# A tighter slot schedule for the heads of two attention stages

### What is the reference?

```python
def _even_mixer(h, w_in, ...):
    aq, ak, av, bq, bk, bv, iq, ik, iw = _split_cols(h @ w_in, EVEN_SIZES)
    aq = _rms_norm(aq.reshape(b, s, A_HEADS, 2, HEAD_DIM), qn_a)      # ak, bq, bk likewise
    ya = _diff_attention(aq, ak, av, lam, _alibi_slopes(A_HEADS))
    ya = _rms_norm(ya, subln_a) * (1.0 - lam_init)
    topk = min(TOPK_MAX, s // 4)
    yb = _dsa_attention(bq, bk, bv, iq, ik, iw, _alibi_slopes(B_HEADS), topk)
    return jnp.concatenate([ya.reshape(b, s, -1), yb.reshape(b, s, -1)], axis=-1)

def _odd_mixer(h, w_in, qn_c, kn_c, sinks):
    q, k, v = _split_cols(h @ w_in, ODD_SIZES)
    q = _rms_norm(q.reshape(b, s, C_HEADS, HEAD_DIM), qn_c)           # k likewise
    return _swa_sink_attention(q, k, v, sinks, _alibi_slopes(C_HEADS))

def second_block(x, ...):
    for l in range(DEPTH):
        ...
        x = x + g1 * (y @ w_out[l])          # y: the mixer's output
        h = _rms_norm(x, norm_ffn[l]) * (1.0 + sc2) + sh2
        x = x + g2 * _swiglu(h, ffn_gate[l], ffn_up[l], ffn_down[l])
```

### Which lines change?

The normalization of a projected tile runs one tile earlier on each engine: the matmul with `bones` in slot 2m+2 in place of 2m+4, the product on VectorE in slot 2m+3 in place of 2m+5, the key's gain on ScalarE in slot 2m+4 in place of 2m+6. Nearly all heads start two slots earlier; in the even stage the second differential head moves ahead of the first pair with a selection (slot 24 in place of 30), which moves from 26 to 28. The columns' order changes with it. The first pass over `oute` takes its input blocks in their natural order, and so its slots.

```diff
--- before.py
+++ after.py
@@ -44,8 +44,8 @@
 
 
 DILATED = (0, 6, 2, 8, 4, 10, 1, 7, 3, 9, 5, 11, 12, 14, 16, 13, 15, 17)
-EVEN = (17, 18, 19, 20, 22, 21, 4, 0, 16, 12, 8, 5, 1, 13, 9, 6, 2, 14, 7, 3, 15, 10, 11)
-ODD = (8, 0, 1, 2, 10, 3, 9, 4, 5, 6, 7, 11)
+EVEN = (17, 18, 19, 20, 21, 22, 4, 0, 8, 5, 1, 16, 12, 9, 13, 6, 2, 14, 7, 3, 15, 10, 11)
+ODD = (8, 0, 1, 10, 2, 3, 9, 4, 5, 6, 7, 11)
 
 CONV_DVE = (0, 1)
 CONV_PE = tuple(j for j in range(KD) if j not in CONV_DVE)
@@ -71,7 +71,7 @@
     Product("mixd", 18, KD, 2, double=(12, 14, 16), banks=(0, 1, 2, 3)),
     Product("outd", 8, 6, 2, (0, 2, 4, 1, 3, 5), banks=(0, 1, 2, 3)),
     Product("gu1", 44, KD, 3, banks=(0, 1, 2, 3, 4, 5)), Product("dn1", 8, KF, 3, banks=(0, 1, 2, 3, 4, 5)),
-    Product("mixe", 23, KD, 2, banks=(0, 1, 2)), Product("oute", 8, KD, 3, (0, 1, 4, 5, 2, 6, 3, 7), banks=(0, 1, 2)),
+    Product("mixe", 23, KD, 2, banks=(0, 1, 2)), Product("oute", 8, KD, 3, banks=(0, 1, 2)),
     Product("gu2", 44, KD, 3, banks=(0, 1, 2, 3, 4, 5)), Product("dn2", 8, KF, 3, banks=(0, 1, 2, 3, 4, 5)),
     Product("mixo", 12, KD, 2, banks=(0, 1, 2)), Product("outo", 8, KD, 3, banks=(0, 1, 2)),
     Product("gu3", 44, KD, 3, banks=(0, 1, 2, 3, 4, 5)), Product("dn3", 8, KF, 3, banks=(0, 1, 2, 3, 4, 5)),
@@ -215,11 +215,11 @@
 
 AFTER_E = by_slot(
     [(3, "const", 0), (13, "gain", 0)] + [(13 + k, "index", k) for k in range(4)] + [(17 + k, "top", k) for k in range(8)]
-    + [(25, "pick", 0)] + differ(0, 20, 24) + sparse(0, 26) + differ(1, 30, 34) + sparse(1, 32) + differ(2, 38, 46)
-    + sparse(2, 40, 4, 8) + differ(3, 44, 49) + sparse(3, 46))
+    + [(25, "pick", 0)] + differ(0, 18, 22) + differ(1, 24, 29) + sparse(0, 28) + sparse(1, 32) + differ(2, 36, 45)
+    + sparse(2, 38, 4, 6) + differ(3, 42, 48) + sparse(3, 44))
 AFTER_O = by_slot(
-    [(3, "const", 0)] + attend(0, 8) + attend(1, 10) + attend(2, 12) + attend(3, 16) + attend(4, 20, (4, 5), 7)
-    + attend(5, 22) + attend(6, 24, (3, 4), 5) + attend(7, 26, (3, 3), 4))
+    [(3, "const", 0)] + attend(0, 6) + attend(1, 8) + attend(2, 12) + attend(3, 14) + attend(4, 18, (4, 5), 7)
+    + attend(5, 20, (3, 4), 5) + attend(6, 22, (3, 3), 4) + attend(7, 24, (3, 3), 4))
 
 
 NORM_SET = (1, 1, 0, 0, 1, 1, 0, 0)
@@ -674,7 +674,7 @@
 
             def project(tiles, s):
 
-                m = (s - 4) // 2
+                m = (s - 2) // 2
                 if s % 2 or not 0 <= m < len(tiles.kind) or tiles.kind[m] == "plain":
                     return
                 n = tiles.bank[m]
@@ -780,7 +780,7 @@
                         pe.wait_ge(S.b7, BANK7_E["sweigh", kt - 4])
 
                 product("mixe", HH[NORM_SET[4]], HL[NORM_SET[4]], T + 2, norm_ready(4), **slotted(slot))
-                product("oute", HH[YE_SET], HL[YE_SET], T, ready, None, lambda kt: slot(46 + PROD["oute"].order.index(kt)))
+                product("oute", HH[YE_SET], HL[YE_SET], T, ready, None, lambda kt: slot(46 + kt))
 
             def odd():
                 def step(what, hp):
@@ -1021,13 +1021,13 @@
             def project(tiles, name, s, gain, outs):
 
                 k = tiles.kind
-                m = (s - 6) // 2
+                m = (s - 4) // 2
                 if s % 2 == 0 and 0 <= m < len(k) and k[m] == "key":
                     ac.wait_ge(S.kr, tiles.no[m] + 1)
                     for rs, o in outs(m):
                         ins = ac.e.activation(o, TM[m % 6][rs, :], ACT.Copy, scale=gain(m)[rs, :])
                     ac.then_inc(ins, S.kc)
-                m = (s - 4) // 2
+                m = (s - 2) // 2
                 if s % 2 == 0 and 0 <= m < len(k) and k[m] != "plain":
                     ac.wait_ge(S.bon, tiles.bank[m] + 1)
                     if k[m] == "value":
@@ -1123,7 +1123,7 @@
 
                 for s in range(46):
                     slot(s)
-                residual("oute", 5, lambda kt: slot(46 + PROD["oute"].order.index(kt)))
+                residual("oute", 5, lambda kt: slot(46 + kt))
 
             def odd():
                 def outs(m):
@@ -1515,7 +1515,7 @@
 
             def project(tiles, s, out_of):
 
-                m, k = (s - 5) // 2, tiles.kind
+                m, k = (s - 3) // 2, tiles.kind
                 if s % 2 and 0 <= m < len(k) and k[m] in ("query", "key"):
                     t, b, q = TM[m % 6], bcol[m % 6], TQ[tiles.norm[m] % 3]
                     dv.wait_ge(S.qex, tiles.norm[m] + 1)
@@ -1650,7 +1650,7 @@
 
                 for s in range(46):
                     slot(s)
-                residual("oute", 5, lambda nt: mod(0, 2, nt), ALU.mult, lambda kt: slot(46 + PROD["oute"].order.index(kt)))
+                residual("oute", 5, lambda nt: mod(0, 2, nt), ALU.mult, lambda kt: slot(46 + kt))
 
             def odd():
                 def step(what, hp):
```

### What does the profiler show before the change?

One profiled execution on the slowest core, in us unless ns is written; L12 is line 12 of the kernel. 1 busy time (PEld: TensorE's weight loads), 2 busy tenths in 40 slices (PEclk: granted clock), 3 DMA queues, 4 the chain that ended last, 5 costly groups with the idle time before them and its releaser, 6 DMA issues.

```text
span 1310.6 us, 24770 instructions
## 1 busy us (share of the span) xinstructions
PE 1210.4 (92%) x9796; PEld 1152.6 (88%) x9796; DVE 960.3 (73%) x1853; ACT 653.4 (50%) x1142; POOL 108.7 (8%) x106
## 2 busy tenths in 40 slices
PE   4978899999998999999978788999989879999999
PEld 4957899999987999999967678999989767999999
DVE  5966598878776888878886658888875555766653
ACT  5326554445446544445555664544444765545431
POOL 2001100002000200004000112000011112100000
PEclk9999899999999999999998989999999989999999
DMA  7487688877853678787633325887865422555552
GB/s 275 142 210 92 225 301 261 252 265 265 271 179 123 196 262 263 236 276 249 219 110 103 103 91 177 272 255 252 275 230 184 133 89 83 191 179 186 184 193 65
DMA packets 81126, 259.36 MB, mean 198 GB/s; under 512 B 8904, under 2 KB 20424, under 8 KB 81012
## 3 DMA queue, kind: packets, MB, share of 16 engines
q1 hardware_dynamic: 81012, 257.79, 62.1%
HBM read 252.68 MB, written 5.08 MB: 197 GB/s over the span
## 4 chain that ended last, share of the span: by engine, by line
PE 68%; DVE 18%; ACT 6%; issue 4%; DMA 1%; POOL 1%; DVEq 0%; ACTq 0%
PE ps L521 61%; DVE wlo L1188 6%; DVE aacc L1194 2%; DVE CV L1194 1%; PE ps L582 1%; DVE X L1194 1%; DMA raw<-wall 1%; ACT HH L840 1%; ACT oS L840 1%; PE ps L617 1%; ACT eS L840 1%; PE ps L613 1%; PE ps L612 1%; PE ps L621 1%; DVE tn L1191 1%
## 5 line engine op out<-in xcount | busy, mean ns | idle before, releaser
L521 PE MATMUL ps<-HH,whi 128*128 128x256 f32 (+1 forms) x2152 | 625.7, 291 | 32.9 <-DVE wlo L1188 13.9
L521 PE MATMUL ps<-HH,wlo 128*128 128x256 f32 (+1 forms) x2152 | 615.3, 286 | 0.0
L521 PE MATMUL ps<-HL,whi 128*128 128x256 f32 (+1 forms) x2152 | 615.0, 286 | 0.0
L840 ACT ACTIVATE whi<-raw 128x1024 fp32r<-128x1024 f32 x363 | 381.0, 1056 | 333.3 <-PE ps L521 328.0
L1188 DVE TENSOR_TENSOR wlo<-raw,whi 128x1024 fp32r<-128x1024 f32 x363 | 444.2, 1228 | 37.2 <-ACT whi L840 36.7
L521 PEld LDWEIGHTS ps<-HH,whi 128*128 128x128 f32 x2152 | 415.7, 193 | 51.7 <-issue 22.4
L521 PEld LDWEIGHTS ps<-HL,whi 128*128 128x128 f32 x2152 | 415.6, 193 | 0.4
L521 PEld LDWEIGHTS ps<-HH,wlo 128*128 128x128 f32 x2152 | 415.4, 193 | 0.0
L521 PE MATMUL ps<-GH,whi 128*128 128x256 f32 x704 | 198.2, 282 | 0.6 <-DVE bcol L1414 0.5
L521 PE MATMUL ps<-GL,whi 128*128 128x256 f32 x704 | 197.5, 281 | 0.0
L521 PE MATMUL ps<-GH,wlo 128*128 128x256 f32 x704 | 197.5, 280 | 0.0
(11 more groups left out here) (207 smaller groups left out, 984.7 us busy)
## 6 DMA issues: line engine op xcount, KB each, us to landing
raw<-wall SPq DMA_DIRECT2D x363, 512.0 KB, 4.3
araw<-ada SPq DMA_DIRECT2D x96, 512.0 KB, 4.7
UR<-uscr SPq DMA_DIRECT2D x24, 142.0 KB, 3.3
scratch<-bvec SPq DMA_DIRECT2D x1, 3072.0 KB
oBB<-kbias SPq DMA_DIRECT2D x16, 192.0 KB, 2.5
aTB<-scratch SPq DMA_DIRECT2D x12, 128.0 KB, 2.4
X<-x_in SPq DMA_DIRECT2D x2, 512.0 KB, 5.9
out<-X SPq DMA_DIRECT2D x8, 128.0 KB, 3.1
```

Of the source, the lines that this page charges most:

```text
L521: ins = pe.e.matmul(o, l, r, start=(kt == p.order[0] and i == 0), stop=(kt == p.order[-1] and i == 2))
L840: ac.then_inc(ac.e.activation(o, i, func, **kw), sem)
```

### What were the times without the change?

| | us |
|---|---|
| median of 3 runs | 1310.7 (1308.67 to 1311.96) |
| the profiled execution | 1311.96, its span 1310.6 |
| TensorE matmul busy | 1210.4 (92%) |
| VectorE busy | 960.3 (73%) |
| ScalarE busy | 653.4 (50%) |
| GpSimd busy | 108.7 (8%) |

### What did the forecast say?

The prediction took the lockstep of one head's chain with the projection's slots to bind both attention stages, with TensorE partly idle. Minus 5.5 plus 1.4, about minus 4 us, gave 1306.5 us, range 1299 to 1315.

### Faster or slower?

Slower: a run takes 0.85% more time than it did.

The changed kernel takes 1321.62 us (1318.02 to 1321.99) against 1309.68 us of the kernel before in the same comparison (1307.47 to 1311.96): a ratio of 1.0085, with a 95% interval of 1.0059 to 1.0110. It is slower by some 11.9 us by the medians. The forecast was 1306.5 us, so it missed in direction as well as in size. The profiled execution took 1320.58 us, its span is 1319.2 us.

The account below looks back on a forecast made before the run.

Parts of the forecast that it names:

- starting the heads earlier: Both attention stages: heads start 2.88 us earlier, 2.54 us of it given back by later steps; gain a few tenths.
- the idle time in the two tails: Tails of both attention stages: transposes stand less often right at their scaling, so 2 to 3 us less idle in each.
- 5.5 us of gain: Both attention stages: the forecast's whole saving, from earlier heads and less idle time in the tails, before the 1.4 us cost.
- the earlier sums: Sum-of-squares matmul half a tile after its tile's end: the wait at the odd stage's start grows by about 1.4 us.
- The forecast's other side: Most of thirty non-plain tiles find VectorE in a weight split, each stalling TensorE 0.3 us more: 9 us, about 1315; slower 0.26.
- The forecast's rival: Weight splits on VectorE stall TensorE 0.3 us more at most of thirty tiles: 9 us against 5.5, about 1315; slower 0.26.

### Why was the prediction wrong?

**The cause.** The kernel became 11.9 us (0.85%) slower, and the largest part of the loss that the runs can place is the packing: in the odd stage the transposes and weightings of head pairs 5 and 6 (of 0 to 7) were moved up by a slot, so that more of them share one with the last pair's exponential. The odd stage changed in full and the even one left alone is 0.47% slower (0.28 to 0.66); the same with the last heads spaced as before differs from the old kernel by 0.06% (-0.10 to 0.21). The packing alone, put on the old kernel, costs 0.33% (0.16 to 0.49), 4.4 us by the medians, and taking it out of the changed kernel brings the loss from 0.85 to 0.52%, some 5 us. So the packing is 0.33 to 0.41%, a little under half of the loss; the rest is not placed as clearly.

**How the packing costs.** ScalarE's list is strictly in order. In the slot in which it starts the last pair's exponential, the old spacing has one weighting (pair 4) and two transposes (pair 5's second, pair 6's first) ahead of it; the change has two weightings (pairs 4 and 5) and both transposes of pair 6. In the changed kernel the last pair's scores start at 1085.17 us on TensorE; ScalarE then does this (timeline of ScalarE: start, us, line, operation, and in brackets how long it sat idle before, and for whom):

```profile
1089.88 0.38 ACT L840 ACTIVATE HH<-ps 128x256 fp32r<-128x256 f32 x1 [2.16 <-PE ps L622]
1091.71 0.39 ACT L840 ACTIVATE HH<-ps 128x256 fp32r<-128x256 f32 x1 [1.45 <-PE ps L622]
1092.16 0.49 ACT L840 ACTIVATE oP<-ps 128x384 f32<-128x384 f32 x1
1093.29 0.49 ACT L840 ACTIVATE oP<-ps 128x384 f32<-128x384 f32 x1 [0.64 <-PE ps L617]
1093.68 0.39 ACT L840 ACTIVATE oS<-oS,oST 128x128 f32<-128x128 f32 x1
...
1100.20 0.49 ACT L840 ACTIVATE oP<-ps 128x384 f32<-128x384 f32 x1 [4.31 <-PE ps L617]
```

Two weighted results (HH) and two transposes (oP) stand ahead of the exponential (oS), three of them with a wait for TensorE, so it starts 8.5 us after its scores. Behind it only one short result is left (HH at 1095.52 us): ScalarE sits idle for 4.31 us until the next transpose. With the odd stage changed but its tail spaced, where the scores start at 1085.82 us:

```profile
1088.88 0.38 ACT L840 ACTIVATE HH<-ps 128x256 fp32r<-128x256 f32 x1 [0.22 <-PE ps L622]
1089.34 0.49 ACT L840 ACTIVATE oP<-ps 128x384 f32<-128x384 f32 x1
1090.53 0.49 ACT L840 ACTIVATE oP<-ps 128x384 f32<-128x384 f32 x1 [0.70 <-PE ps L617]
1090.92 0.39 ACT L840 ACTIVATE oS<-oS,oST 128x128 f32<-128x128 f32 x1
...
1093.03 0.48 ACT L840 ACTIVATE oP<-ps 128x384 f32<-128x384 f32 x1
```

One weighting and two copies stand ahead of the exponential, it starts 5.1 us after its scores, and pair 6's second transpose and weighting are left to fill the time behind it. The delay varies with what comes ahead: it was 7.4 us in the changed kernel with only its tail spaced, 5.8 us in the old kernel and 6.9 us there with the packing. TensorE shows the other side of it. Its timeline at the last pair's first transpose, in the changed kernel:

```profile
1099.26 0.90 PE L617 MATMUL ps<-ident,oS 128*128 128x128 f32 x3 [2.86 <-POOL oS L1719]
```

And with the odd stage changed, its tail spaced:

```profile
1095.62 0.55 PE L617 MATMUL ps<-ident,oS 128*128 128x128 f32 x3 [0.88 <-POOL oS L1719]
```

TensorE waits 2.86 us there in place of 0.88, and goes on at a lower clock: 0.90 in place of 0.55 us for the same three transposes. In the tail, the stretch from the last pair's scores to the table load for the next norm, TensorE is idle for 5.0 us in three kernels with the packing (the changed one, the odd stage alone changed, the packing alone on the old kernel). It is idle for 2.1 us in both kernels with the changed odd stage and a spaced tail, and for 3.0 us in the old kernel.

The rest of the longer tail is the clock. In the changed kernel the tail takes 23.1 us and in the same kernel with its tail spaced 18.6; of the 4.5 us, 2.9 are idle time and 1.6 are longer busy time at a granted clock of 0.77 in place of 0.86. TensorE was busy for 1.40 of the 4.2 us ahead of 1099.2 us, and from there to 1105 us its granted clock is 0.50, the lower of its two levels (1.2 of 2.4 GHz); with the tail spaced, in the same kernel, it is 1.00 from 1088 us to the end of the stage at 1101. Such a fall is not the packing's alone: the old kernel has one too (0.55 from 1093.9 to 1097 us).

**The forecast: starting the heads earlier is worth a few tenths of a microsecond.** Right in sign and too small, and not shown as early scores. The first scores of the odd stage came no earlier (12.0 us into the stage, before 11.8), although one projection tile less stands ahead of them. But the earlier normalization alone in the odd stage costs 0.27% (0.11 to 0.43), and with the earlier heads, spaced tail, 0.06%; the difference, some 2.8 us, is the worth of the earlier heads with their columns, with an interval about as wide as itself.

**The forecast: the idle time in the two tails shrinks by 2 to 3 us each.** This is the step that failed. It took the tails as idle time that an earlier start would fill, 5 of its 5.5 us of gain, and did not follow the last heads' steps slot by slot. TensorE's idle time grew instead: in the odd tail from 3.0 to 5.0 us, in the whole odd stage from 16.9 to 22.2, in the even stage from 26.5 to 29.9. The odd tail took 23.1 us in place of 17.6, of which the forecast had counted some 2.5 us, two steps of the output projection that now stand behind the last scores. The even stage took 144.9 us before and 145.1 after, no gain; that it got no longer goes with a higher granted clock in it, 0.93 in place of 0.89, which the forecast did not have. The change there alone measures 1.0016 (0.9997 to 1.0034).

**The forecast: the earlier sums cost 1.4 us, at the odd stage's start.** Too small. In the odd stage alone they cost 0.27%, some 3.5 us. The sum waits for a product that stands in VectorE's list behind a head's scores and a weight split: ahead of one sum of the odd stage (1034.84 us) the chain has a split of 1.14 us at 1032.62, the product at 1033.75 and the square at 1034.19.

**The forecast's other side: stalls of 0.3 us at thirty tiles, 9 us, 1315 us in all.** The stalls came, fewer and larger: in the changed kernel TensorE waits 34.3 us at 21 sums and value transposes of both stages (14.3, 7.3, 11.7 and 1.0). But a wait is not a loss. With the earlier normalization alone those waits were 35.9 us (14.9, 4.5, 11.4 and 5.1), and the time rose by 3.5 us, as waits of before went away. The forecast's rival had the direction, by a mechanism that carries about a quarter of the loss (0.23% of 0.85%), so its direction was in good part luck.

**Was it the weight split?** Moving the split behind the product took 16 us off the changed kernel, but also 14 us off the old one (0.9902, 0.9875 to 0.9930). A delay that costs both kernels nearly the same can't explain how they differ: with it gone from both, the changed kernel is still 0.7% slower.

**What stays open.** The odd stage (0.47%) and the even one (0.16%, its interval reaching zero) make 0.63%, against 0.85% (0.59 to 1.10) for the whole change. The gap lies within the intervals. It is wider without the packing: the changed kernel with its tail spaced is 0.52% slower than the old one (0.34 to 0.70), while the even stage changed alone (0.16%) and the odd stage changed alone with a spaced tail (0.06%) make 0.22%. The runs don't show whether the two stages act on each other, nor where these 0.3% arise. One small piece lies behind the even stage: from its table load to the odd stage the traces show 230.0 to 230.4 us in the four kernels whose even stage normalizes earlier and 229.0 to 229.3 in the five with the even stage unchanged, all with the split in its old place.

### What carries over to other kernels?

Where engines run fixed lists in order, look at the end of a pipelined stretch by itself: drawing steps together to finish "one slot earlier" can put the last item's longest chain behind other items' short steps, and leave nothing to hide it. A wait that appears in a table is not time lost until the stretch's length says so; compare lengths between fixed marks. And try a suspected bottleneck on the kernel before as well: here moving the weight split behind the product was worth 14 us in the old schedule and 16 in the changed one, more than the whole change.

### What was not expected of the hardware?

GpSimd's scaling of a head pair, the same two instructions on the same shapes, takes 1.61 us in some places and 2.50 to 2.72 us in others. It is slow where VectorE makes a weight split at the same time. In the changed kernel's tail (timeline of VectorE and GpSimd):

```profile
1096.54 1.19 DVE L1188 TENSOR_TENSOR wlo<-raw,whi 128x1024 fp32r<-128x1024 f32 x1
1096.71 2.50 POOL L1719 TENSOR_TENSOR oS<-oS,oST 128x256 f32<-128x256 f32 x2 [8.48 <-DVE oST L1684]
```

In the kernel before, at the same step with no split under way:

```profile
1092.27 1.61 POOL L1719 TENSOR_TENSOR oS<-oS,oST 128x256 f32<-128x256 f32 x2 [8.23 <-DVE oST L1684]
```

GpSimd takes 0.89 us longer and the split no longer (1.19 us, elsewhere 1.13 to 1.22). The Trainium skill's page "GPSIMD Engine Reference", section "Specifications", says that GpSimd shares its SBUF interfaces with VectorE and meets contention from VectorE instructions with two SBUF inputs; the split is one (raw and whi), and these rows agree. That this step falls on a split may add about 0.9 us to the packed tail, an estimate from the two rows (2.50 less 1.61); no run took it away by itself, and with the packing on the old kernel the step took 1.61 us.

The granted clock differed between two kernels with the same list of the odd stage: in one trace of each, its tail took 18.6 us at 0.86 with the even stage changed and 16.4 us at 1.00 with the even stage as before. A stretch with waits so differed by 2 us without any change in its own steps, with TensorE idle for 2.1 us in both; whether that goes with the program or with the execution is not shown.
